# The second norm's rows transposed by DMA, and the order of a few steps around the last mixer tile

### What is the reference?

```python
u = causal_short_conv(cc * cx, conv_w[l])
y_conv = (cb * u) @ w_branch_conv[l]
merged = jax.nn.sigmoid(g_a + ba) * y_attn + jax.nn.sigmoid(g_b + bb) * y_conv
x = x + gate1 * (merged @ w_out[l])
h2 = rmsnorm(x, g_norm_mlp[l]) * (1.0 + scale2) + shift2
x = x + gate2 * (jnp.square(jax.nn.relu(h2 @ w_mlp_in[l])) @ w_mlp_out[l])
```

### Which lines change?

- The transposes on TensorE and their evictions go. SyncE issues four transposing transfers per tile, `xn[i]` to `h2s`, one as each block is normalised (`sp_flip`), and VectorE modulates `h2s` in place, half behind gate 4 and half behind gate 5 (`dve_flip`); for tile 7 behind units 1 and 2 of the MLP.
- In the convolution, VectorE makes a channel block's two taps with the third unit rather than the second.
- The first P1 of the MLP is issued ahead of the last output projection, whose last two banks are chosen to suit. The last of tile 7's gate sums moves from GpSimd to VectorE.
- In the attention, GpSimd's pair sums (`pool_sum`, L1310 before) are issued one step earlier, ahead of its share of the convolution.
- In the last group of the MLP's second half, the final products are reordered on VectorE.

```diff
@@ pe @@
             for f in range(8):
                 self.pe_gate(E, t, f)
-                if f == 1:
-                    self.pe_flip(E, t - 1)
+        self.pe_p1(E, 0, 0)
         for i in range(4):
             self.pe_out(E, 7, i)
+        self.turn += 2
         for G in range(4):
             for i in range(8):
                 self.pe_mlp_in(E, G, i)
-                if G == 0 and 1 <= i <= 2:
-                    self.pe_flip(E, 7, (2 * i - 2, 2 * i - 1))
@@ act @@
-                if f == 1:
-                    self.act_flip(E, t - 1)
@@ dve @@
             for f in range(8):
                 self.dve_gate(E, t, f)
+                if f in (4, 5):
+                    self.dve_flip(E, t - 1, f - 4)
...
-                if G == 0 and i in (1, 3, 5):
+                if G == 0 and i in (0, 3, 5):
                     self.dve_w1(E, 6 + i // 2)
                 if G == 0 and 1 <= i <= 2:
-                    self.dve_flip(E, 7, 2 * i - 1)
+                    self.dve_flip(E, 7, i - 1)
@@ dve_conv @@
             E.tensor_tensor(out=z[:, 2:514], in0=self.psf(b), in1=self.ccs, op=ALU.mult).then_inc(self.free[b], 1)
+        elif m == 2:
             E.wait_ge(sem('tap0'), v + 1)
             E.scalar_tensor_tensor(out=u, in0=z[:, 1:513], scalar=self.convw[:, c * 3 + 1:c * 3 + 2], in1=u,
                                    op0=ALU.mult, op1=ALU.add).then_inc(sem('tap1'), 1)
...
-        elif m == 2:
             b = self.wait_full(E, ('cb', t, c))
@@ dve_gate @@
+        if t == 7 and f == 7:
+            E.wait_ge(self.sem('mrg'), 63)
+            self.wait_free(E, ('ya', t, f))
+            E.tensor_tensor(out=self.mrg[:, f, :], in0=self.sa[s], in1=self.sb[s], op=ALU.add).then_inc(self.sem('mrg'), 1)
@@ dve_flip @@
+        E.wait_ge(self.sem('h2t'), 64 * t + 64)
+        for k in range(4 * half, 4 * half + 4):
+            op = E.tensor_scalar(out=self.h2s[:, k, :], in0=self.h2s[:, k, :], scalar1=self.modc[:, 16 + k:17 + k],
+                                 scalar2=self.modc[:, 24 + k:25 + k], op0=ALU.mult, op1=ALU.add)
+        op.then_inc(self.sem('h2m'), 1)
@@ dve_mlp_out, last group @@
+            g2, xa = self.g2b[:, 512:1024], self.xo[2][:, 512:1024]
+            E.wait_ge(sem('xo1'), 256)
+            E.tensor_tensor(out=u2, in0=u2, in1=g2, op=ALU.mult).then_inc(sem('last'), 1)
+            E.wait_ge(sem('last'), 1)
+            E.tensor_tensor(out=xa, in0=xa, in1=u2, op=ALU.add).then_inc(sem('last'), 1)
+            b = self.wait_full(E, ('P3', 'o', g))
+            E.wait_ge(sem('last'), 2)
+            E.tensor_tensor(out=u2, in0=self.psf(b), in1=g2, op=ALU.mult).then_inc(self.free[b], 1)
             self.wait_free(E, ('P3', 'o', g))
...
+            E.tensor_tensor(out=xa, in0=xa, in1=u2, op=ALU.add).then_inc(sem('last'), 1)
@@ pool @@
+        self.pool_sum(E, 0)
         for gp in range(192):
             hi, pm = divmod(gp, 16)
+            self.pool_sum(E, gp + 1)
             for n in self.conv_units(gp):
                 if n % 3 == 1:
                     self.pool_conv(E, 0, n // 3)
-            if not self.pair(gp)[2]:
...
@@ sp @@
             self.sp_x1(E, t - 1)
+            self.sp_flip(E, t - 1)
...
         self.sp_x1(E, 7)
+        self.sp_flip(E, 7)
...
+    def sp_flip(self, E, t):
+        if t < 7:
+            self.wait_free(E, ('cb', t + 1, 7))
+            E.wait_ge(self.sem('carry'), 8 * t + 16)
+        else:
+            E.wait_ge(self.sem('h2d'), 16 * t)
+        for i in range(4):
+            E.wait_ge(self.sem('xn2'), 4 * t + i + 1)
+            E.dma_start_transpose(out=self.h2s[:, :, i * 128:(i + 1) * 128], in_=self.xn[i]).then_inc(self.sem('h2t'), 16)
     def sp_h2d(self, E, t):
-        self.wait_free(E, ('h2', t, 2))
-        self.wait_free(E, ('h2', t, 3))
+        E.wait_ge(self.sem('h2m'), 2 * t + 2)
         E.dma_start(out=self.io['h2d'][t], in_=self.h2s).then_inc(self.sem('h2d'), 16)
```

More of the change, by code:

```diff
@@ L456, in pe_out @@
         for half in range(2):
-            b = self.take(E, ('o', t, i, half))
+            if t == 7 and i == 3:
+                b = self.take(E, ('o', t, i, half), self.slot['o', 7, 0, half][0])
+            else:
+                b = self.take(E, ('o', t, i, half))
             for f in range(8):
@@ L461, in pe_out, with pe_p1 @@
             mm.then_inc(self.full[b], 1)
[L463 to L472, removed]
+    def pe_p1(self, E, G, i):
+        if i == 0:
+            E.wait_ge(self.sem('hs%d' % (G % 2)), (32, 64, 96, 128)[G])
+        for p in (2 * i, 2 * i + 1):
+            q, c = self.place[p]
+            if G == 0:
+                E.wait_ge(self.sem('w1s'), 4 * q + 4)
+            b = self.take(E, ('P1', G, p))
+            for k in range(4):
+                mm = E.matmul(self.psf(b), lhsT=self.w1t[q][:, 0, k, c * 128:(c + 1) * 128], rhs=self.hs[G % 2][0][:, k, :],
+                              start=k == 0, stop=k == 3, skip_group_check=True)
             mm.then_inc(self.full[b], 1)
@@ L478, in pe_mlp_in @@
         h = self.hs[G % 2]
[L479 to L482, removed]
+        if G or i:
+            self.pe_p1(E, G, i)
+        banks = {('a', p): self.slot['P1', G, p][0] for p in (2 * i, 2 * i + 1)}
+        for name, wi, hi, bank in (('P6', 4, 4, 'x'), ('P2', 1, 1, 'a'), ('P7', 5, 5, 'x'),
                                    ('P5', 3, 3, 'y'), ('P4', 2, 6, 'x'), ('P3', 6, 2, 'y')):
             for p in (2 * i, 2 * i + 1):
-                if G == 0 and name == 'P1':
-                    E.wait_ge(self.sem('w1s'), 4 * self.place[p][0] + 4)
                 if i == 0 and hi >= 3 and p == 0:
@@ L597, in act @@
                 self.act_mlp_in(E, G, i)
-                if G == 0 and 1 <= i <= 2:
-                    self.act_flip(E, 7, (2 * i - 2,))
         for g in range(16):
@@ L617, in act_norm @@
                 E.wait_ge(self.sem('xo_add'), 63)
-                E.wait_ge(self.sem('last'), 2)
+                E.wait_ge(self.sem('last'), 3)
             if g or not r:
@@ L732, in act_squares @@
         if t:
-            self.wait_full(E, ('h2', t - 1, 3))
+            E.wait_ge(self.sem('h2t'), 64 * t)
         else:
@@ L746, in act_sd2 @@
         E.activation(out=sums[:, 4:8], in_=sums[:, 0:4], func=AF.Sqrt).then_inc(self.sem('sd2'), 1)
[L748 to L760, removed]
     def act_p1(self, E, n):
@@ L767, in act_p1 @@
                 E.wait_ge(self.sem('relu'), 8 * n - 2)
+            else:
+                self.wait_full(E, ('o', 7, 3, 1))
             E.activation(out=self.pv1[s][0], in_=self.psf(b), func=AF.Copy).then_inc(self.free[b], 1)
@@ L800, in act_mlp_in @@
                 if n == 3 and m == 0 and s == 0:
-                    self.wait_full(E, ('h2', 7, 3))
+                    E.wait_ge(self.sem('h2t'), 512)
                 E.activation(out=self.fst_of(n)[:, (4 - m) % 4, :, s, :], in_=self.rl[s].rearrange('p (g t) -> p g t', g=2),
@@ L815, in dve @@
         E.wait_ge(sem('csig'), 1)
-        E.tensor_tensor(out=self.cact, in0=self.c_sb, in1=self.c_sig, op=ALU.mult).then_inc(sem('cact'), 1)
+        E.tensor_tensor(out=self.cact, in0=self.c_sb, in1=self.c_sig, op=ALU.mult).then_inc(sem('csig'), 1)
         for i in range(4):
@@ L819, in dve @@
             self.dve_row(E, i)
-        E.wait_ge(sem('cact'), 1)
+        E.wait_ge(sem('csig'), 2)
         for cg in range(4):
@@ L1093, in dve_rstd2, with dve_flip @@
         E.reciprocal(out=sums[:, 8:12], in_=sums[:, 4:8]).then_inc(self.sem('rstd2'), 1)
[L1095 to L1104, removed]
+    def dve_flip(self, E, t, half):
+        E.wait_ge(self.sem('h2t'), 64 * t + 64)
[3 more added lines that the diff above has]
+        op.then_inc(self.sem('h2m'), 1)
     def dve_norm2(self, E, t):
@@ L1237, in dve_mlp_out @@
         else:
-            E.wait_ge(sem('g2b'), 16)
+            E.wait_ge(sem('g1b'), 32)
         b = self.wait_full(E, ('P2', 'o', g))
@@ L1250, in dve_mlp_out @@
         E.tensor_tensor(out=p1, in0=self.psf(b), in1=p1, op=ALU.add).then_inc(self.free[b], 1)
-        b = self.wait_full(E, ('P3', 'o', g))
-        E.tensor_tensor(out=u2, in0=self.psf(b), in1=u2, op=ALU.add).then_inc(self.free[b], 1)
         if g < 15:
+            b = self.wait_full(E, ('P3', 'o', g))
+            E.tensor_tensor(out=u2, in0=self.psf(b), in1=u2, op=ALU.add).then_inc(self.free[b], 1)
             self.dve_f_last(E, g + 1)
         else:
-            xa = self.xo[2]
+            g2, xa = self.g2b[:, 512:1024], self.xo[2][:, 512:1024]
[3 more added lines that the diff above has]
+            E.tensor_tensor(out=xa, in0=xa, in1=u2, op=ALU.add).then_inc(sem('last'), 1)
+            b = self.wait_full(E, ('P3', 'o', g))
+            E.wait_ge(sem('last'), 2)
+            E.tensor_tensor(out=u2, in0=self.psf(b), in1=g2, op=ALU.mult).then_inc(self.free[b], 1)
             self.wait_free(E, ('P3', 'o', g))
[L1258 to L1261, removed]
+            E.tensor_tensor(out=xa, in0=xa, in1=u2, op=ALU.add).then_inc(sem('last'), 1)
```

(12 more changed lines are left out.)

### What did one profiled run look like?

How to read it: one execution, slowest core, us unless ns; L and a number is a source line. 1 busy time by engine, 2 the same in 40 slices (tenths; PEclk the granted TensorE clock), 3 DMA queues, 4 the chain that set the end, 5 groups by cost and what they waited for, 6 DMA issues and landing times.

```text
span 2380.1 us, 36849 instructions; the slowest of 8 cores (2370.6 to 2380.1 us)
## 1 busy us (share of the span) xinstructions
PE 2270.0 (95%) x11386; PEld 1112.1 (47%) x11612; DVE 1252.4 (53%) x1800; ACT 924.9 (39%) x1659; POOL 654.0 (27%) x761
## 2 busy tenths in 40 slices
PE   3999999999998999999999999989999999999998
PEld 3555455555554444444444444434444444444443
DVE  4442256666667352433425243466665676656554
ACT  2552344545551322313132231347788883111111
POOL 0011387512121231323223232330000022444443
PEclk9999999999999999999999999999999999999999
DMA  8974245251246721212122220754333497444442
GB/s 249 266 229 143 74 144 178 67 116 50 63 111 120 155 69 47 71 45 71 56 80 72 69 71 29 176 124 142 99 115 125 101 215 217 166 188 160 185 169 106
DMA packets 106437, 293.50 MB, mean 123 GB/s; under 512 B 8964, under 2 KB 62468, under 8 KB 92936
## 3 DMA queue, kind: packets, MB, share of 16 engines
q1 hardware_dynamic: 87256, 233.46, 29.4%
q0 software_dynamic: 17264, 54.53, 12.8%
q10 hardware_dynamic: 1728, 3.15, 0.5%
HBM read 231.33 MB, written 101.71 MB: 140 GB/s over the span
## 4 chain that ended last, share of the span: by engine, by line
PE 86%; DMA 4%; issue 3%; DVE 3%; ACT 2%; POOL 1%; SPq 1%; DVEq 0%; ACTq 0%; POOLq 0%
PE ps L520 16%; PE ps L494 14%; PE ps L410 13%; PE ps L344 11%; PE ps L426 9%; PE ps L223 6%; PE ps L439 4%; PE ps L459 4%; PE ps L448 2%; DMA big<-w_ada 2%; DVE big L1003 1%; PE ps L370 1%; DMA big<-x 1%; PE ps L385 1%; DMA big<-h2d 1%
## 5 line engine op out<-in xcount | busy, mean ns | idle before, releaser
L494 PE MATMUL ps<-big 128*128 128x512 bf16 x1756 | 388.2, 380 | 12.8 <-ACT big L768 5.1
L520 PE MATMUL ps<-big 128*128 128x512 bf16 x1756 | 385.5, 379 | 4.3 <-DVE big L1234 1.1
L344 PE MATMUL ps<-big 128*128 128x512 bf16 x1484 | 355.1, 381 | 3.0 <-issue 0.4
L410 PE MATMUL ps<-big 128*128 128x512 bf16 x1503 | 335.2, 380 | 1.9 <-issue 0.2
L494 PEld LDWEIGHTS ps<-big 128*128 128x128 bf16 x1792 | 175.2, 98 | 224.9 <-issue 17.4
L520 PEld LDWEIGHTS ps<-big 128*128 128x128 bf16 x1792 | 175.1, 98 | 214.5 <-issue 3.8
L410 PEld LDWEIGHTS ps<-big 128*128 128x128 bf16 x1536 | 149.8, 98 | 178.1 <-issue 1.4
L426 PE MATMUL ps<-big 128*128 128x512 bf16 x1005 | 229.1, 379 | 3.7 <-DVE big L1053 1.9
L344 PEld LDWEIGHTS ps<-big 128*128 128x128 bf16 x1536 | 143.5, 98 | 145.5 <-issue 4.5
L684 ACT ACTIVATE big<-big 128x384 bf16<-128x384 f32 (+1 forms) x192 | 111.8, 583 | 231.5 <-DVE big L1003 229.9
L1016 DVE TENSOR_TENSOR big<-ps,big 128x512 f32<-128x512 f32 x128 | 138.0, 1078 | 86.7 <-PE ps L394 58.0
(11 more groups left out here) (151 smaller groups left out, 2911.1 us busy)
## 6 DMA issues: line engine op xcount, KB each, us to landing
big<-x SPq DMA_DIRECT2D x64, 512.0 KB, 7.0
fd<-big SPq DMA_DIRECT2D x128, 256.0 KB, 3.0
big<-fd SPq DMA_DIRECT2D x32, 1024.0 KB, 7.1
big<-w_ada SPq DMA_DIRECT2D x24, 1024.0 KB, 6.7
x1s<-big SPq DMA_DIRECT2D x32, 512.0 KB, 2.7
big<-x1s SPq DMA_DIRECT2D x32, 512.0 KB, 4.0
out<-big SPq DMA_DIRECT2D x32, 512.0 KB, 2.7
vd<-big POOLq DMA_DIRECT2D x24, 512.0 KB, 6.8
```

Of the source, the lines that this page charges most:

```text
L344: mm = E.matmul(self.psf(b), lhsT=w[:, k, m, :], rhs=self.h_chunk(tc)[:, k, :], start=k == 0, stop=k == 7)
L410: mm = E.matmul(self.psf(b), lhsT=self.wc[c // 4][:, (1, 2, 0)[m], k, (c % 4) * 128:(c % 4) * 128 + 128], rhs=self.hc[t % 2][:, k, :], sta ...
L494: mm = E.matmul(self.psf(b), lhsT=self.w1t[q][:, wi, k, c * 128:(c + 1) * 128], rhs=h[hi][:, k, :], start=first and k == 0, stop=k == 3, s ...
L520: mm = E.matmul(self.psf(b), lhsT=rows[:, j, :], rhs=self.w2t[q][:, c, wi, :], start=first and j == 0, stop=j == 15, skip_group_check=True)
```

### How long did it take before?

| | |
|---|---|
| time, three runs | 2381.53, 2464.25 and 2596.8 us |
| the profiled execution | 2381.64 us, span 2380.1 us on the slowest core (2370.6 to 2380.1) |
| granted TensorE clock | 0.994 to 0.995 on every core |
| busy: TensorE | 2270.0 us, 95% |
| busy: VectorE, ScalarE, GpSimd | 1252.4, 924.9, 654.0 us |
| chain that ended last | TensorE 86%, DMA 4%, issue 3%, VectorE 3%, ScalarE 2% |

### What did the forecast say?

TensorE was taken to bound the kernel. Transposes 15.5, pair sums 4, early P1 1 and last group 1 summed to 21.5 us off the profiled 2381.6: 2360 us, range 2336 to 2400.

### What happened to the run time?

The kernel needs nearly the same time, 0.19% more.

The changed kernel takes 2386.39 us (median of 16 runs) against 2382.58 us of the kernel before, measured again beside it in as many runs. The runs in which one die ran at a lower clock are left out of every ratio and interval and of all further medians (2385.24 us for the changed kernel and 2381.16 for the one before), which leaves one of the experiments a single time and no interval. The ratio is 1.0019, with a 95% interval of 1.0012 to 1.0027: the changed kernel is slower by about 0.2%, some 4.5 us, where a gain of 21.5 us was forecast.

A forecast was written before the change was run, and what follows sets the result against it.

The forecast's parts named there:

- TensorE bounds the tile loop, and the transposes hold it for 1.94 us a tile, 15.5 us in all: Mixer tile loop: removing 32 transposes a tile frees 1.94 us of TensorE, 15.5 us over eight tiles, nearly all gained.
- The four transposing transfers fit into 27 us of slack: Each tile: four 256 KB transfers fit some 27 us between normalised rows and fifth gate, even several times slower than stores.
- The strongest way to the slower side: Transfers need 45 us a tile, VectorE stalls TensorE some 15 us in seven tiles: about 2465 us; over 2% slower: 0.12.
- P1 ahead of the output projection fills a wait, counted as 1 us gained: Hand-over to the MLP: P1 fills a 2.8 us wait, but next products still wait for VectorE's sums; 1 us gained.
- Work on other engines is free until it makes TensorE wait, and VectorE's eight multiplies fit its idle time: Mixer tile loop: other engines' work costs nothing until TensorE waits; VectorE's eight in-place multiplies fit its idle time.
- The pair sums issued a step early, counted as 4 us gained: Attention: pair sums ahead of GpSimd's convolution work take part of TensorE's 11.0 us wait for L1310; 4 us gained.
- The last group's order, 1 us: End of the MLP's second half: reordering the last group gains 1 us.

### Why was the prediction wrong?

The forecast was 2360 us, a gain of 21.5 us, and the kernel became slower by about 4.5 us. The main cause of the measured outcome: TensorE stands still for 22.1 us in front of the first product P1 of the MLP, which the change put ahead of the last output projection, because the load that P1 needs goes out 15 us late and then shares the DMA engines with weight loads. With the load issued ahead of the store in front of it, or VectorE's modulation moved from gates 4 and 5 to gates 2 and 3, all else as changed, the wait was gone and the kernel took 2374.2 and 2369.2 us, ratios of 0.9949 and 0.9927 to the kernel before in place of 1.0019.

- *TensorE bounds the tile loop, and the transposes hold it for 1.94 us a tile, 15.5 us in all.* Right for six tiles of eight. The six tile periods that the trace shows whole fell by 10.7 us, 1.8 each. The last two tiles' share lies in the hand-over to the MLP, where the late load took it back: with the transposing transfers alone, without the other parts of the change, that stage still grew by 1.8 us. That kernel took 2366.7 us against 2381.0, but 6.4 of these 14 us were gained before the first of these transposes.
- *The four transposing transfers fit into 27 us of slack.* Right, by far: each landed 3.2 us after its issue, and all four some 16 us before VectorE turned to them. The strongest way to the slower side, transfers of 45 us a tile, did not happen; the loss came by a way that the prediction did not name. The Trainium skill says on the page Advanced Engine Details and Errata, in the section X-Bar Transpose (TRN2), that such transfers are as fast as regular ones. This trace has 3.2 us for 256 KB beside 2.6 us for an ordinary store of 512 KB, so a single one of this size was slower here; the rate of many was not measured.
- *P1 ahead of the output projection fills a wait, counted as 1 us gained.* This is the step that failed. The prediction asked what P1 would fill and what the products behind it wait for, and not when P1's own operand would be there at its new, earlier place. In the kernel before that load went out at 1535.67, as soon as gate 3 of the last tile was through, landed within 6.5 us and was first used 42 us after the gate. The change drew the use forward to 24 us after that gate and, through VectorE, put the issue off to 15 us after it. The load then took 30 us, and TensorE, which came to P1 at 1545.0, waited 22.1 us for it. Behind that wait TensorE's granted clock had fallen as well: it was 0.61 on average over the 22 us, and the eight products of P1 took 3.55 us where they take 1.89 at the full clock.
- *Work on other engines is free until it makes TensorE wait, and VectorE's eight multiplies fit its idle time.* True of their length, 2.3 us for each half, and missed for their place. SyncE issues in the order of its list: the store of `h2s` waits for the second half of the multiplies, and the load that stands behind the store waits with it, although its own condition was met at about 1521. For 9 us of that the DMA engines were idle. When the load went, the weights issued by GpSimd and the store went with it, and 1 MB took 30 us, against 6.5 us for the same load in the kernel before. The Trainium skill has this on the page DMA: Bandwidth & Descriptors, in the section Issuing engines are not separate DMA queues: transfers from any engine run on the same 16 DMA engines and interleave. The trace agrees, with a DMA share of 1.00 over the 22 us.
- *The pair sums issued a step early, counted as 4 us gained.* The sign was wrong. They took 2.9 us off their own wait and made TensorE wait 7.3 us, against 1.4, for products that GpSimd makes for the modulation vector in the same stretch. On core 0 the attention's projections took 475.9 us in place of 462.4; with the sums put back they took 464.1, and the kernel 2381.0 us. Only 2.6 us of it came back behind them.
- *The last group's order, 1 us.* Not seen: the stage of the MLP's second half took 389.9 us against 389.4 (means over the eight cores).
- *What the prediction put at nothing.* The later taps in the convolution gained 6 to 7 us in the stretch behind the attention's projections: 151.2 us with them and 157.9 without, the pair sums as before in both. The first stage, up to the attention's first projection, gained 6.2 us; the trace shows GpSimd's first load of `wv` issued at 40.41 in place of 21.90 us and less waiting of TensorE there, but no run undid that line alone.

By stages (means over the eight cores), the changed kernel gained 10.7 us in the tile periods, 6.2 in the first stage and 7.7 behind the attention's projections, and lost 18.1 in the hand-over and 11.7 in the projections: some 5 us more in sum, as measured. That the time still lies within the forecast's range of 2336 to 2400 is luck: losses and gains that it had not priced nearly cancel. With the modulation early and the sums put back, everything else as changed, the kernel took 2354.5 us, 1.1% under the kernel before. So the forecast's 2360 was within reach, though not by its sum: about half of that gain comes from the taps and the first stage.

What stays open: what the later `wv` load is worth by itself, and how the 18.1 us of the hand-over divide between the late issue and the sharing of the DMA engines with the weights.

### What carries over to other kernels?

Before moving work to an earlier place on the engine that bounds the kernel, look up when each of its operands lands, and follow the issue of that load back through the issuing queue's list: a load can be held by a store in front of it, and the store by an engine with time to spare. Where a step is put later on an idle engine, ask what waits for its result in an in-order list, not only whether the step fits. A change of several parts is worth taking apart, stage by stage: here the part with the transposes gained 10.7 us in the tiles, and moving the modulation and putting the pair sums back was worth more than 25 us. The run that was to hold the transposing transfers alone held a moved load in the first stage as well, and 6 of its 14 us came in that stage; only the times by stage showed it.

### What did the runs show of the hardware?

A transposing transfer from on-chip memory to on-chip memory, 128 x 1024 in bf16, takes SyncE 1.28 us to issue and lands in 3.2 us (3.1 to 3.5 over 32 of them), in 1,056 packets each by the pages' counts of packets under 512 B ((42756 − 8964) / 32). The stores of x1 in the same tiles showed no price for it: they landed in 2.6 us as against 2.7 in the kernel before.

TensorE's clock in the attention fell behind small waits. A wait and three windows of core 0 (length; busy time of each engine; granted clock, DMA share, GB/s), the changed kernel:

```profile
357.31 1.10 PE L326 MATMUL ps<-big 128*128 128x512 f32 x2 [2.13 <-POOL big L1430]
...
360.00:365.00 5.00, 4.78 (x15) 2.13 (x15) 0.78 (x1) 1.19 (x2) 5.00 (x6) 0.50 1.03 229
...
360.00:400.00 40.00, 39.62 (x237) 22.43 (x240) 24.47 (x33) 16.44 (x32) 25.73 (x27) 0.93 0.59 163
...
440.00:480.00 40.00, 35.95 (x213) 20.89 (x217) 23.92 (x33) 15.85 (x29) 13.56 (x17) 0.91 0.28 73
```

and with the modulation early and the sums put back:

```profile
360.00:400.00 40.00, 39.77 (x256) 23.23 (x259) 26.78 (x38) 18.83 (x37) 27.00 (x30) 1.00 0.60 178
...
440.00:480.00 40.00, 39.57 (x246) 22.20 (x252) 26.64 (x34) 17.43 (x33) 8.63 (x14) 0.96 0.32 82
```

From 360 to 400 us TensorE is as busy in both (39.62 and 39.77 us) and does 237 matmuls in place of 256: behind a wait of 2.1 us the granted clock stands at 0.50, the lower of its two levels of 1.2 and 2.4 GHz, from 360 to 365 us, and is 0.93 over the 40 us rather than 1.00. Over the attention's projections TensorE's listed waits on core 0 are 20.9 us in the changed kernel and 14.7 with only the sums put back, 6.2 us more, and the stage is 11.8 us longer. So a wait cost more than its length here, and busy time hides the rest.
